# Last two down-projection slots of the final expert pair by column halves, and another closing layer norm

**Profiler page.** The page is one execution under the profiler, slowest core; times in us unless marked ns, Lnnn a source line. Parts: engine busy times, 40 slices in busy tenths (PEclk is TensorE's granted clock), DMA queues, the critical chain, the costliest instruction groups (busy, mean ns, idle before and its releaser), DMA issues.

```text
span 1445.8 us, 22668 instructions
## 1 busy us (share of the span) xinstructions
PE 1383.3 (96%) x9117; PEld 1228.7 (85%) x9117; DVE 979.7 (68%) x1354; ACT 757.9 (52%) x915; POOL 99.5 (7%) x112
## 2 busy tenths in 40 slices
PE   5999999999999999999999998999999999999995
PEld 5999998789988888879999887887888788888884
DVE  5446557455766477666544466668788898898887
ACT  3545478334324327734334327732676677677672
POOL 1000023100001110001222010002000000000000
PEclk9999999999999999999999999998999999999998
DMA  6543343445543635334545544441797998889885
GB/s 241 201 176 117 146 147 117 161 160 208 193 154 117 218 124 204 146 134 158 204 176 188 192 178 167 158 167 43 288 353 290 350 347 323 338 328 352 341 326 227
DMA packets 43674, 305.84 MB, mean 212 GB/s; under 512 B 4864, under 2 KB 5120, under 8 KB 7744
## 3 DMA queue, kind: packets, MB, share of 16 engines
q1 hardware_dynamic: 41328, 295.69, 55.6%
q0 software_dynamic: 2256, 8.88, 1.8%
HBM read 303.51 MB, written 1.05 MB: 211 GB/s over the span
## 4 chain that ended last, share of the span: by engine, by line
PE 79%; DVE 10%; DMA 4%; issue 3%; ACT 3%; POOL 1%; POOLq 0%; DVEq 0%; SPq 0%; ACTq 0%
PE g_ps L557 18%; PE g_ps L559 17%; PE g_ps L558 17%; PE a_ps L557 5%; PE a_ps L559 5%; PE a_ps L558 5%; PE a_ps L562 4%; DMA raw<-w_dram 4%; PE a_ps L566 3%; DVE w_lo L1511 3%; ACT w_hi L1190 2%; PE o_ps L562 2%; DVE tiny L1558 1%; DVE x L1642 1%; POOL tiny L472 1%
## 5 line engine op out<-in xcount | busy, mean ns | idle before, releaser
L1511 DVE TENSOR_TENSOR w_lo<-raw,w_hi 128x2048 fp32r<-128x2048 f32 x240 | 549.3, 2292 | 244.3 <-ACT w_hi L1190 242.9
L1190 ACT ACTIVATE w_hi<-raw 128x2048 fp32r<-128x2048 f32 x240 | 459.2, 1914 | 260.1 <-PE a_ps L559 88.2
L557 PE MATMUL g_ps<-w_hi,x_hi 128*128 128x256 f32 (+1 forms) x720 | 244.6, 340 | 11.5 <-DVE x_lo L1608 8.4
L557 PE MATMUL g_ps<-x_hi,w_hi 128*128 128x256 f32 x880 | 252.3, 287 | 0.0
L558 PE MATMUL g_ps<-x_lo,w_hi 128*128 128x256 f32 x880 | 249.6, 284 | 0.0
L559 PE MATMUL g_ps<-x_hi,w_lo 128*128 128x256 f32 x880 | 249.4, 283 | 0.0
L559 PE MATMUL g_ps<-w_hi,x_lo 128*128 128x256 f32 (+1 forms) x720 | 239.3, 332 | 0.0
L558 PE MATMUL g_ps<-w_lo,x_hi 128*128 128x256 f32 (+1 forms) x720 | 238.9, 332 | 0.0
L557 PEld LDWEIGHTS g_ps<-x_hi,w_hi 128*128 128x128 f32 x880 | 169.3, 192 | 4.3 <-issue 4.3
L558 PEld LDWEIGHTS g_ps<-x_lo,w_hi 128*128 128x128 f32 x880 | 169.4, 193 | 0.0
L559 PEld LDWEIGHTS g_ps<-x_hi,w_lo 128*128 128x128 f32 x880 | 169.4, 192 | 0.0
(11 more groups left out here) (287 smaller groups left out, 1996.7 us busy)
## 6 DMA issues: line engine op xcount, KB each, us to landing
raw<-w_dram SPq DMA_DIRECT2D x279, 1024.0 KB, 4.9
arena<-rows_dram POOLq DMA_DIRECT2D x3, 1024.0 KB, 5.4
x<-x_dram SPq DMA_DIRECT2D x2, 512.0 KB, 6.7
extra<-extra_dram POOLq DMA_DIRECT2D x1, 1024.0 KB, 6.0
extra<-rows_dram POOLq DMA_DIRECT2D x2, 512.0 KB, 3.8
y_spare<-rows_dram POOLq DMA_DIRECT2D x4, 256.0 KB, 4.9
out_dram<-x SPq DMA_DIRECT2D x2, 512.0 KB, 2.7
extra<-gains_dram SPq DMA_DIRECT2D x1, 512.0 KB, 4.6
```

The source lines that it names most:

```text
L557: pe.matmul(ps, lh, rh, start=start, stop=False, skip_group_check=True)
L1190: act.activation(w_hi[w_place(s)][:, :], raw[PLACE[s]][:, :], ACT.Copy).then_inc(hi_done, 1)
L1511: dve.tensor_tensor(w_lo[w_place(s)][:, :], raw[PLACE[s]][:, :], w_hi[w_place(s)][:, :].bitcast(F32), ALU.subtract).then_inc(lo_done, 1)
```

**Starting point.**

| what | before |
|---|---|
| median of three runs | 1451.19 us |
| the profiled execution's own time, and its span | 1447.58 us, 1445.8 us |
| busy PE / DVE / ACT / POOL | 96% / 68% / 52% / 7% of the span |
| granted TensorE clock, mean | 0.988 of full |
| output transfers: number, size, issue to landing | 2, 512 KB, 2.7 us |
| a table load of ACT, mean of one | 1283 ns |
| ACT reading an accumulated sum (128x1), mean of one | 190 ns |

**Computes.**

```python
def layer_norm(x, g, b):
    mu = jnp.mean(xf, -1, keepdims=True)
    var = jnp.mean(jnp.square(xf - mu), -1, keepdims=True)
    return ((xf - mu) * lax.rsqrt(var + LN_EPS) * g + b).astype(x.dtype)
...
def moe_swiglu(h, w_router, wg, wu, wd):
...
    for e in range(N_EXPERTS):
        out = out + gate[..., e:e + 1].astype(h.dtype) * swiglu(h, wg[e], wu[e], wd[e])
...
h = layer_norm(ALPHA * h + f, ln2_g[l], ln2_b[l])     # the last statement
```

**Modification.** In the last pass over an expert pair the down slots 9 and 10 are no longer multiplied slot by slot. Expert 0 is scattered after slot 8. Then column half 0 of both slots is multiplied, then half 1, and ACT can convert half 0 on a semaphore of its own. The additions of the scattered rows also give row sums, ACT sums the centred squares into a variance, POOL adds the epsilon and takes the power per tile, DVE writes centred times gain to `z`, and the output leaves in four transfers of 256 KB.

```diff
--- before.py
+++ after.py
@@ -248,6 +248,8 @@
         zero_col = sb("zero_col", [P, 1])
 
         f_acc = view(0, (NT, D))
+        end_sum = tiny[:, 252:256].rearrange("p (t n) -> p t n", t=NT)
+        end_eps, end_mean, end_bias, end_var = tiny[:, 251:252], tiny[:, 232:234], tiny[:, 234:236], tiny[:, 236:238]
         upto = view(6144, (NT, S))
 
         def rounded(name, at, shape):
@@ -322,6 +324,7 @@
         m_silu, m_hid = sem("m_silu"), sem("m_hid")
         m_tr, m_back, m_ytr, m_yhi, m_y, m_osb, m_sct, m_acc = (
             sem("m_" + n) for n in ("tr", "back", "ytr", "yhi", "y", "osb", "sct", "acc"))
+        m_first, e_mean, e_var = sem("m_first"), sem("e_mean"), sem("e_var")
         out_done = sem("out_done")
 
 
@@ -449,9 +452,11 @@
                 for s in range(MOE, MOE + PLACES):
                     load(s, s + N_SLOTS - MOE, (N_SLOTS - MOE) * i)
             for t in range(NT):
-                sp.wait_ge(n_h, 4 * 6 + 2 * t + 2)
-                sp.dma_start(out.rearrange("b (t p) d -> p (b t) d", p=P)[:, t, :], x[:, t, :]).then_inc(out_done, 16)
-            sp.wait_ge(out_done, 32)
+                for b in range(2):
+                    cols = slice(512 * b, 512 * b + 512)
+                    sp.wait_ge(n_h, 4 * 6 + 2 * t + b + 1)
+                    sp.dma_start(out.rearrange("b (t p) d -> p (b t) d", p=P)[:, t, cols], x[:, t, cols]).then_inc(out_done, 16)
+            sp.wait_ge(out_done, 64)
 
         @block.gpsimd
         def _(pool):
@@ -460,6 +465,7 @@
             pool.dma_start(extra[:, 0:E_ALL], a["extra"][0][:, 0:E_ALL]).then_inc(extra_in, 16)
             own(pool.memset(zero_col[:, :], 0.0))
             own(pool.memset(tiny[:, 226:228], -0.5))
+            own(pool.memset(end_eps, LN_EPS))
             own.sync()
             pool.memset(fox_rows[:, :].bitcast(F32), 0.0).then_inc(z_pad, 1)
 
@@ -547,7 +553,12 @@
                         pool.tensor_tensor(t_lo[:, t, :], x[:, t, :], t_hi[:, t, :].bitcast(F32),
                                            ALU.subtract).then_inc(m_tlo, 1)
                     load_both_rows(6)
-                    two_roots()
+                    for t in range(NT):
+                        a_ = tiny[:, 224 + t:225 + t]
+                        pool.wait_ge(e_var, t + 1)
+                        own(pool.tensor_tensor(a_, end_var[:, t:t + 1], end_eps, ALU.add))
+                        own.sync()
+                        pool.tensor_tensor(tiny[:, 228 + t:229 + t], a_, tiny[:, 226 + t:227 + t], ALU.pow).then_inc(root_done, 1)
 
         @block.tensor
         def _(pe):
@@ -1135,17 +1146,20 @@
 
             def down(i, last):
 
+                def half_of(c, k, n):
+
+                    m, w = 2 * c + k, weights(MOE + FT + c, (2, D))
+                    return parts_mm(a_ps[2 * (m // 11) + n][:, :], (ym_hi[:, m, :], ym_lo[:, m, :]),
+                                    pick(w, lambda r: r[:, k, n * 512:(n + 1) * 512]), m % 11 == 0, m % 11 == 10)
+
                 pe.wait_ge(m_back, 1 + i)
-                for c in range(UNITS):
+                for c in range(UNITS - 2 if last else UNITS):
                     s = MOE + FT + c
                     pe.wait_ge(lo_done, s + 1 + 33 * i)
                     pe.wait_ge(m_y, (UNITS if c == 5 else c + 1) + UNITS * i)
-                    w = weights(s, (2, D))
                     for k in range(2):
-                        m = 2 * c + k
                         for n in range(2):
-                            mm = parts_mm(a_ps[2 * (m // 11) + n][:, :], (ym_hi[:, m, :], ym_lo[:, m, :]),
-                                          pick(w, lambda r: r[:, k, n * 512:(n + 1) * 512]), m % 11 == 0, m % 11 == 10)
+                            mm = half_of(c, k, n)
                     mm.then_inc(used, 1)
                     if c == 0:
                         turn_hidden(UNITS - 1, i, False)
@@ -1156,19 +1170,30 @@
                         else:
                             pe.wait_ge(m_xlo, 4 + q + 4 * i)
                         gather(q, o_ps)
-
+                if not last:
+                    return
+                pe.wait_ge(m_hid, UNITS + UNITS * i)
+                pe.wait_ge(m_osb, 2 + 4 * i)
+                for t in range(NT):
+                    for n in range(2):
+                        scatter(banks[t][n], t, n, 0, True, False)
+                for n in range(2):
+                    for c in (UNITS - 2, UNITS - 1):
+                        pe.wait_ge(lo_done, MOE + FT + c + 1 + 33 * i)
+                        for k in range(2):
+                            mm = half_of(c, k, n)
+                        if n == 1:
+                            mm.then_inc(used, 1)
+                        elif c == UNITS - 1:
+                            mm.then_inc(m_first, 1)
+
+            banks = [[g_ps[0], g_ps[1]], [g_ps[2], o_ps]]
             gate_up(0, False)
             before = loops_of(pe)
             with pe.Fori(0, before) as i:
                 down(i, False)
                 gate_up(i + 1, True)
             down(before, True)
-            banks = [[g_ps[0], g_ps[1]], [g_ps[2], o_ps]]
-            pe.wait_ge(m_hid, UNITS + UNITS * before)
-            pe.wait_ge(m_osb, 2 + 4 * before)
-            for t in range(NT):
-                for n in range(2):
-                    scatter(banks[t][n], t, n, 0, True, False)
             for n in range(2):
                 pe.wait_ge(m_osb, 3 + n + 4 * before)
                 for t in range(NT):
@@ -1481,12 +1506,17 @@
                             if c in GATHER and not last:
                                 q = GATHER.index(c)
                                 next_x(q, 5 + q + 4 * i)
-                        high_out(1, i)
-
-                    def high_out(e, i):
-                        act.wait_ge(used, MOE + FT + (6 if e == 0 else 11) + 33 * i)
+                        high_out(1, i, last)
+
+                    def high_out(e, i, last=False):
+                        if not last:
+                            act.wait_ge(used, MOE + FT + (6 if e == 0 else 11) + 33 * i)
                         act.wait_ge(m_back, 1 + i)
                         for n in range(2):
+                            if last and n == 0:
+                                act.wait_ge(m_first, 1)
+                            elif last:
+                                act.wait_ge(used, MOE + FT + 11 + 33 * i)
                             act.activation(o_hi[:, e, n * 512:(n + 1) * 512], a_ps[2 * e + n][:, :], ACT.Copy,
                                            scale=gate_of[:, e:e + 1]).then_inc(m_ohi, 1)
 
@@ -1496,6 +1526,11 @@
                         down(i, False)
                         gate_up(i + 1)
                     down(before, True)
+                    unread = y_spare[0][:, :, :].rearrange("p a b -> p (a b)")[:, FT * P:FT * P + NT * D].rearrange("p (a b) -> p a b", a=NT)
+                    for t in range(NT):
+                        act.wait_ge(e_mean, t + 1)
+                        act.activation(unread[:, t, :], x[:, t, :], ACT.Square, bias=end_bias[:, t:t + 1], scale=D ** -0.5,
+                                       accum_out=end_var[:, t:t + 1]).then_inc(e_var, 1)
 
         @block.vector
         def _(dve):
@@ -2165,22 +2200,36 @@
 
                 def gathered(t, n):
                     xs = x[:, t, cols(n)]
-                    own(dve.tensor_tensor(xs, xs, banks[t][n][:, :], ALU.add))
+                    own(dve.tensor_tensor_reduce(xs, xs, banks[t][n][:, :], 1.0, 0.0, ALU.add, ALU.add, end_sum[:, t, n:n + 1]))
+
+                def mean_of(t):
                     own.sync()
-                    summed(6, t, n)
-
-                dve.wait_ge(m_sct, 2 * before + 1)
+                    dve.tensor_scalar(end_bias[:, t:t + 1], end_sum[:, t, 0:1], end_sum[:, t, 1:2], -D ** -1.5,
+                                      ALU.add, ALU.mult).then_inc(e_mean, 1)
+                    own(dve.tensor_scalar(end_mean[:, t:t + 1], end_sum[:, t, 0:1], end_sum[:, t, 1:2], -1.0 / D,
+                                          ALU.add, ALU.mult))
+
+                def scattered(n):
+                    dve.wait_ge(m_sct, 2 * before + 1 + n)
+                    own(dve.tensor_tensor(tiny[:, 238 + n:239 + n], const[:, 0:1], const[:, 1:2], ALU.add))
+
+                dve.wait_ge(rows_in, ROWS_IN[6])
+                scattered(0)
                 for t in range(NT):
                     gathered(t, 0)
-                dve.wait_ge(m_sct, 2 * before + 2)
-                gathered(0, 1)
-                ready(6, 0)
-                centre(6, 0)
-                finish(6, 0)
-                gathered(1, 1)
-                ready(6, 1)
-                centre(6, 1)
-                finish(6, 1)
+                scattered(1)
+                for t in range(NT):
+                    gathered(t, 1)
+                    mean_of(t)
+                for t in range(NT):
+                    y = tiny[:, 228 + t:229 + t]
+                    own.sync()
```

(6 more changed lines are left out.)

**Estimate beforehand.** The bound was the last 26 us: PE's down products, conversion, scatter, serial DVE norm. DVE ending 2.9 us sooner plus 0.2 from the last transfer gave about 3.1 us gain, so 1448.1 us, range 1445.8 to 1450.6.

**Outcome.** Run time stayed within half a per cent, down by 0.32%.

Over 20 runs of each kernel the changed one took 1445.99 us (median) against 1450.05. The ratio is 0.9968, 95% interval [0.9958, 0.9979], so the change is worth 4.6 us (3.0 to 6.1) by the ratio: (1 - 0.9968) x 1450.05. The two medians differ by 4.06 us. The profiled execution took 1445.08 us with a span of 1443.3.

What follows compares the result with a forecast made beforehand.

Steps and rivals of the forecast that it cites:

- the likeliest case: Whole kernel: time stays within 0.3% of before, chance 0.77; forecast 1448.1 us, a gain of about 3.1 us.
- The norm on DVE saves 2.4 us: Closing norm: four statistics of 0.69 us and two aggregations leave DVE, four tiny operations come; DVE ends at 1439.8 against 1442.67.
- the first root: Closing norm, first tile: POOL's power result, forecast near 1434.5 after additions, ACT's squares and POOL's add and power.
- POOL adds and then takes 1.53 us for the power: Closing norm, per tile: after ACT's squares POOL does an add, then a power of 1.53 us, giving the root.
- The additions start about 0.5 us sooner: Ahead of the norm: DVE starts adding scattered rows near 1428.7, only 0.5 us sooner, after its exposed conversion of half 1.
- PE waits 1.00 us for slot 9: Last down slots: PE idles 1.00 us before slot 9's low part; expert 0's scatter fills it, PE ending about 0.7 us sooner.
- ACT's squares take 1.05 us plus 0.19: Closing norm: ACT's squares of the first tile take 1.05 us, plus 0.19 for the accumulator read.
- The last transfer may land 0.2 us sooner: Output at the end: the last transfer, half as large, may land 0.2 us quicker than 2.7.
- The strongest way to the other side: Closing norm: a 1.28 us table load before the squares and a 1.5 us POOL add use up the gain; 1451.2 to 1452 us.

**Why the predicted gain was too small.**

The measured time, 1445.99 us, lies in the predicted range (1445.8 to 1450.6). But the likeliest case, at 0.77, was no change beyond 0.3%, with 1448.1 us and a gain of 3.1 us, and the kernel became 0.32% faster [0.21%, 0.42%], 4.6 us by the ratio. The path was the right one (down products, conversion, scatter, a serial norm on DVE, the last transfer), and three sizes on it were wrong. The traces show 3.8 us.

**The main cause is the new closing norm.** From DVE's first addition to its last instruction the kernel before took 13.53 us and the changed one 10.55. With the norm changed alone this stretch took 10.46 us and the kernel 0.9981 [0.9968, 0.9994] of its time. DVE lost the four statistics of 0.69 us and the two aggregations of 0.21, and it waits once for the power, 0.72 us, instead of twice, 0.46 and 0.45. Of the 2.98 us, 2.63 are work taken off DVE and 0.35 are less idle time. Reordering the two tiles with the old statistics gives 1.10 us, so the order alone does not explain the gain. The last transfer gives another 0.6 us.

Point by point:

- *The norm on DVE saves 2.4 us* (11.1 predicted between the first addition and the end). This term failed most: the stretch measured 10.55, so 3.0 were saved. About 0.35 of the difference is the first root, which came 5.4 us after the first addition instead of 5.8, and the reason is the price of the power in the next point; the other 0.2 is neighbouring instructions on DVE that overlap, 5.1 us from the root to the end where I summed 5.3.
- *POOL adds and then takes 1.53 us for the power.* This step is what held the estimate of the root too late, and it was wrong in its parts. The power took 0.56; the add took 1.10, most of it standing behind DVE's centring, which ran from 1433.69 to 1434.97, while the second add, with no centring beside it, took 0.18. Add and power together ended 1.74 us after the add began. So the 1.53 of the old trace was a price of its neighbour and not of the operation, and I carried it over as if it were fixed. The old trace could have told: of the 14 powers on one column in the kernel before, the eight that did not begin beside a centring took 0.55 to 0.57 us, five of them beside a DVE subtraction that reads PSUM.
- *The additions start about 0.5 us sooner*, because PE fills its idle wait with expert 0's scatter, while half of the conversion comes to stand exposed. The filling happened, and PE was as much sooner as forecast: its last matmul of slots 9 and 10 and of expert 0's scatter started 4.06 us behind the last split (the low part of slot 10) instead of 4.81. But the conversion of column half 1, now exposed, was priced at 0.65 on ACT and 0.70 on DVE; it took 0.69 and 0.75, and ACT started only 0.43 us after that matmul had. So the additions start 0.22 us sooner. Even this much depends on when slot 10 comes. In the four traces with the old order where its low part came 2.4 to 2.6 us after slot 9's, the stretch from the last split to the first addition is 6.11 to 6.23 us, and with the column halves, at 2.60 and 2.65 us, 5.94 and 5.84: 0.2 to 0.4 us less. In the two with the old order where it came 3.1 and 3.2 us after, the stretch is 5.88 and 5.97 us, so that nothing is left of the difference. The times resolve no gain either: with the column halves alone the kernel took 0.9993 [0.9981, 1.0005] of before, and without them, with norm and transfers together, 0.9974 [0.9962, 0.9987].
- *PE waits 1.00 us for slot 9.* This was a misreading: 1.00 us is the idle time of PE's weight loads. The first matmul of slot 9 shows 0.58, and it starts 0.97 us after the one ahead of it where 0.23 is usual, so about 0.74 were lost. The 0.7 us that the sum used fits this.
- *ACT's squares take 1.05 us plus 0.19.* They took 1.15 and 0.19. The copy that I took the number from has no bias column. The Trainium skill, ScalarE: Activation LUTs, section What ACT_TABLE_LOAD costs, puts an activation with a bias column at about 280 ns plus 0.833 ns per element, which gives an estimate of 1.13 us for 1024 elements; the trace agrees with 1.13 and 1.15.
- *The last transfer may land 0.2 us sooner.* Nothing stood behind the 0.2, and it was 0.6: from DVE's last instruction to the end 2.51 us instead of 3.13, and 2.47 with the four transfers alone. Landing takes 2.0 to 2.1 us for 256 KB and 2.6 to 2.7 for 512. By the fit in the Trainium skill, DMA: Bandwidth & Descriptors, section Anatomy of one DMA, which is made for transfers issued by GpSimd, 256 KB less would be worth an estimated 0.6 us; the traces agree for these, issued by SP.
- *The strongest way to the other side* was a table load before the squares and an expensive add on POOL. No table load appeared, and the add's 1.10 was paid for by a power that was 1 us cheaper.

So the predicted sum 0.5 + 2.4 + 0.2 should have been 0.2 + 3.0 + 0.6 = 3.8 us, 0.26% of the time, and its 0.2 is the least certain of the three. Whether the remaining 0.8 us up to the measured 4.6 is real stays open: the interval of the timing, 3.0 to 6.1 us, holds both.

**What to carry to other kernels.**

Before a duration is carried into a changed schedule, look at what the neighbouring engines ran beside it, and at the same instruction elsewhere in the same trace: a tiny GpSimd operation cost 0.56 us alone and 1.53 beside a DVE operation with two SBUF inputs, and the trace of the kernel before had both. In a serial tail the size of the last transfer is a term of its own: half of it was worth 0.6 us here, a sixth of what the traces show. When a tail is cut at an event, look at how much its first stretch differs between runs that share the schedule: here by 0.35 us, more than the 0.2 that I first put down to the change. Filling an idle wait on PE pays only as far as the next engine in the chain can use the earlier finish: here PE was 0.75 us sooner and DVE's additions 0.22.

**What the runs showed of the hardware.**

GpSimd's power on a 128x1 column takes 0.55 to 0.58 us, and 1.53 when DVE's centring (two SBUF tensors in, 128x1024, 1.28 us) starts shortly ahead of it: in the kernel before the centring began at 1438.95, ended at 1440.23, and the power, begun at 1439.11, ended at 1440.64.

```profile
1438.95 1.28 DVE L1585 SCALAR_TENSOR_TENSOR x<-x,tiny,arena 128x1024 f32<-128x1024 f32 x1
```

With the centring held back until the power had come, both powers took 0.56 us. Beside DVE's addition with one input in PSUM it took 0.56 too. The Trainium skill, SBUF — State Buffer, section SBUF: two separate sides, calls the port pair that DVE and GpSimd share an exclusive lock, taken by a DVE operation with two SBUF inputs against a GpSimd operation that reads SBUF. These runs agree for a GpSimd operation that starts second: a wait until DVE's end and then about 0.4 us for the power, and 0.06 us for the add in the changed kernel, which takes 0.18 alone. The other way round the traces show two things. A GpSimd subtraction of 128x1024 started within 0.01 us of DVE's centring in the middle of the kernel before; it took 2.35 us, and the centring 3.44 instead of 1.28. But in the changed kernel DVE's final scaling, also with two SBUF inputs, started at 1436.29 while the second power ran until 1436.48, and took 1.41 us as the later one did: no wait shows there.

Additions that also deliver a row sum cost DVE no more than plain ones (0.68 us against 0.67 to 0.69 for 128x512), with a read of the accumulator of 0.08 us that overlaps the next instruction; a `bn_stats` over the same data cost 0.69.
